# A hybrid FFN and mixer layer: the stretch between the two FFNs is dissolved into tiles 7 to 9

**Trace summary.** The page is one execution under the profiler, slowest core; times in us unless marked ns, Lnnn a source line. Parts: engine busy times, 40 slices in busy tenths (PEclk is TensorE's granted clock), DMA queues, the critical chain, the costliest instruction groups (busy, mean ns, idle before and its releaser), DMA issues.

```text
span 3127.0 us, 46486 instructions; the slowest of 8 cores (3101.2 to 3127.0 us)
## 1 busy us (share of the span) xinstructions
PE 2827.9 (90%) x12760; PEld 1277.9 (41%) x12760; DVE 1531.3 (49%) x2265; ACT 1836.0 (59%) x2998; POOL 278.0 (9%) x402
## 2 busy tenths in 40 slices
PE   7899899989899898855798999999999999999997
PEld 3344343434344343321343444444444444444443
DVE  4245555555555555475265644535435425415442
ACT  3245757566657565563766557376486586588321
POOL 1102021110202021203000000000000000000000
PEclk9999999999999999977899999999999999999998
DMA  9995756575756666424163453724524524423664
GB/s 177 229 238 166 192 166 198 156 196 160 188 165 170 179 168 180 131 90 124 59 193 97 162 183 121 227 92 147 182 82 154 166 74 148 150 72 102 206 208 145
DMA packets 177411, 488.13 MB, mean 156 GB/s; under 512 B 22856, under 2 KB 23368, under 8 KB 176328
## 3 DMA queue, kind: packets, MB, share of 16 engines
q1 hardware_dynamic: 154416, 400.15, 40.5%
q0 software_dynamic: 22176, 83.97, 13.6%
q10 hardware_dynamic: 576, 1.05, 0.1%
HBM read 438.48 MB, written 108.27 MB: 175 GB/s over the span
## 4 chain that ended last, share of the span: by engine, by line
PE 63%; DMA 12%; DVE 10%; ACT 7%; issue 6%; POOL 1%; SPq 1%; DVEq 0%; ACTq 0%; POOLq 0%
PE ps L1031 22%; PE ps L1046 17%; PE ps L1002 7%; PE ps L1011 7%; PE ps L1056 5%; DMA AR<-gu1b 5%; PE ps L1117 3%; DMA AR<-gu 2%; DMA AR<-dn 2%; DMA AR<-h 2%; DVE AR L1684 2%; DVE AR L1531 1%; DVE AR L1534 1%; PE ps L987 1%; DMA AR<-xT 1%
## 5 line engine op out<-in xcount | busy, mean ns | idle before, releaser
L1031 PE MATMUL ps<-AR 128*128 128x512 bf16 x5632 | 1369.2, 386 | 103.5 <-DMA AR<-gu1b 36.8
L1031 PEld LDWEIGHTS ps<-AR 128*128 128x128 bf16 x5632 | 552.2, 99 | 787.0 <-issue 186.0
L1228 ACT ACTIVATE AR<-ps 128x512 bf16<-128x512 f32 (+3 forms) x1152 | 623.7, 566 | 196.3 <-PE ps L1002 156.7
L1046 PE MATMUL ps<-AR 128*128 128x512 bf16 x2816 | 725.1, 381 | 13.0 <-DMA AR<-dn 7.8
L1002 PE MATMUL ps<-AR 96*128 96x512 bf16 (+4 forms) x1152 | 426.3, 370 | 61.9 <-ACT AR L1228 53.0
L1011 PE MATMUL ps<-AR 128*96 128x512 bf16 (+3 forms) x1152 | 425.7, 370 | 4.4 <-DVE AR L1687 2.3
L1046 PEld LDWEIGHTS ps<-AR 128*128 128x128 bf16 x2816 | 274.5, 98 | 328.8 <-issue 26.5
L1751 DVE SCALAR_TENSOR_TENSOR AR<-AR,ps 128x512 f32<-128x512 f32 x176 | 120.6, 685 | 405.2 <-ACT AR L1427 404.0
L1708 DVE TENSOR_TENSOR AR<-AR,ps 128x512 bf16<-128x512 f32 x176 | 120.5, 686 | 385.4 <-ACT AR L1365 233.1
L1684 DVE RECIPROCAL AR<-ps 32x512 f32<-32x512 f32 x52 | 174.4, 3354 | 241.6 <-PE ps L1011 240.8
L1188 ACT ACTIVATE AR<-ps 128x512 f32<-128x512 f32 x192 | 113.9, 593 | 209.6 <-PE ps L1117 106.3
(11 more groups left out here) (132 smaller groups left out, 2270.0 us busy)
## 6 DMA issues: line engine op xcount, KB each, us to landing
AR<-gu2b SPq DMA_DIRECT2D x176, 512.0 KB, 4.0
AR<-gu1b SPq DMA_DIRECT2D x132, 512.0 KB, 6.7
AR<-dn2b SPq DMA_DIRECT2D x128, 352.0 KB, 3.0
AR<-dn1b SPq DMA_DIRECT2D x112, 352.0 KB, 3.4
h<-AR SPq DMA_DIRECT2D x128, 256.0 KB, 4.3
AR<-h SPq DMA_DIRECT2D x128, 256.0 KB, 4.4
AR<-xT SPq DMA_DIRECT2D x116, 256.0 KB, 6.7
AR<-woutb SPq DMA_DIRECT2D x32, 512.0 KB, 4.4
```

The source lines that it names most:

```text
L1031: ins = e.matmul(ps, lhsT=Wv[:, o:o + 128], rhs=XN[kc], start=kc == 0, stop=kc == 7)
L1046: ins = e.matmul(ps, lhsT=Wv[:, o:o + 128], rhs=HID[j], start=j == 0, stop=j == 21)
L1228: e.activation(out=pt(a, t)[:, qlo:T], in_=ps[:, qlo:T], func=AF.Exp, scale=SCALE).then_inc(s_p, 1)
```

**Timings so far.**

- median of 3 runs: 3122.11 us (3118.55 to 3359.86)
- span of the profiled execution, slowest core: 3127.0 us
- spans of the 8 cores: 3101.2 to 3127.0 us, clocks 0.960 to 0.966
- TensorE busy: 2827.9 us, 90%
- VectorE busy: 1531.3 us, 49%
- ScalarE busy: 1836.0 us, 59%
- GpSimd busy: 278.0 us, 9%
- mean DMA rate: 156 GB/s
- chain that ended last: PE 63%, DMA 12%, DVE 10%, ACT 7%, issue 6%

**Task.**

```python
h = x
f = swiglu(rms_norm(h, g_ffn1_pre), w_gate1, w_up1, w_down1)
h = h + 0.5 * rms_norm(f, g_ffn1_post)
m = hybrid_mixer(rms_norm(h, g_mix_pre), positions, ...)
h = h + rms_norm(m, g_mix_post)
f = swiglu(rms_norm(h, g_ffn2_pre), w_gate2, w_up2, w_down2)
h = h + 0.5 * rms_norm(f, g_ffn2_post)
```

**Change tried.** The passage and its loop (`TAIL` as a loop, `tail_steps`) are gone; one loop over 16 tiles remains. Mixer 6 runs beside tile 7 and the first slots of tile 8, mixer 7 beside tile 8 and the first slots of tile 9, with their recurrences. Attentions 0 and 1 run in slots 3 to 11 of tiles 7 and 8, attention 2 in slots 27 to 29 of tile 8 and 0 to 7 of tile 9. Their output projections are in slots 12 to 15 in tiles 7 and 8. As the projection weights still occupy the memory, keys, values and queries of attentions 0 and 1 (and the last key block of attention 2) are loaded a pair of heads at a time into small places; attention overwrites the latent, query and key/value projection weights, which are loaded again after it, in both tiles. All heads are inverted by VectorE's reciprocal (ScalarE did 12 of them before). Tile 7 uses the tanh form of the gate, as the second FFN does, with two VectorE products. Tile 7's and 8's mixer output and the following norm use the `HI` buffers, and the residual is loaded into `HF`.

```diff
+LATE = (NT - 1, NT)
+def chain_slot(n):
+    return 12 if n in LATE else 8
+def attention_slots(a):
+    n = a + 7
+    if a < 2:
+        return [(n, s) for s in range(3, 12)]
+    if a == 2:
+        return [(n - 1, s) for s in range(27, 30)] + [(n, s) for s in range(8)]
+    return [(n - 1, s) for s in range(22, 30)] + [(n, s) for s in range(8)]
...
-ACT_HEADS = [(0, 1), (0, 3), (0, 5), (0, 7)] + [(1, h) for h in range(8)]
...
+        def streamed(a, kc):
+            return a < 2 or (a == 2 and kc >= 8)
...
+                def load_unit(a, j, t):
+                    p = unit_place(a, j, t)
+                    old = unit_there(a, j, t)
+                    if old is not None:
+                        e.wait_ge(s_pv, unit_left(a, *old))
...
+                    e.dma_start(out=unit_keys(a, p)[0:64, :, :], in_=KTd[t, 2 * j:2 * j + 2, :, :].rearrange("h p t -> p h t")).then_inc(d_un[p], 16)
+                    e.dma_start(out=unit_keys(a, p)[64:96, :, :], in_=KRd[t, :, :].unsqueeze(1).broadcast_to([32, 2, T])).then_inc(d_un[p], 16)
+                    e.dma_start(out=unit_values(a, p), in_=Vd[t, :, :, 160 * j:160 * j + 160].rearrange("s p x -> p s x")).then_inc(d_un[p], 16)
...
+                def reload_lat(a):
+                    e.wait_ge(s_pv, pairs_before(a + 1))
+                    e.wait_ge(d_pw, 16 * (7 + 3 * a))
+                    e.dma_start(out=WLAT, in_=wlat[:, :]).then_inc(d_pw, 16)
+                def reload_projections(a):
+                    e.wait_ge(s_wo, 8 * a + 8)
+                    e.wait_ge(d_pw, 16 * (8 + 3 * a))
+                    e.dma_start(out=WQ, in_=wqb[:, :]).then_inc(d_pw, 16)
+                    e.wait_ge(d_pw, 16 * (9 + 3 * a))
+                    e.dma_start(out=WKV, in_=wkvb[:, :]).then_inc(d_pw, 16)
...
+                        if n in LATE:
+                            if s == 9:
+                                load_yl(n - 7)
+                            if s == 12:
+                                reload_lat(n - 7)
+                            if s == 17:
+                                reload_projections(n - 7)
...
-                for n in range(NT):
+                for n in range(NF):
                     for s in range(SLOTS):
                         main(n, s)
-                        for i, v in active(n, s):
-                            units(i, pre_units(i, v))
-                        if s == 20 and n < NT - 1:
-                            sum_up("pre", n + 1)
-                for v in range(TAIL):
-                    for t in tail_steps(v):
-                        attention(0, t)
-                    if v in (13, 14):
-                        for c in range(4 * (v - 13), 4 * (v - 13) + 4):
-                            project_out(0, c)
...
+                        side(n, s)
```

More of the change, by code:

```diff
@@ L72, in norm_order @@
     out = [(("pre", 0), 8)]
-    for n in range(NT):
+    for n in range(NF):
+        i, a = n - 1, n - 7
         if n > 0:
-            out.append((("prem", n - 1), 8))
-        if n < NT - 1:
-            out.append((("pre", n + 1), 8))
[L78 to L85, removed]
+            out.append((("post", n - 1), 8))
+        if 0 <= i < NT:
+            out.append((("prem", i), 8))
+        if 0 <= a < NT:
+            out.append((("postm", a), 8))
+        if n < NF - 1:
+            out.append((("pre", n + 1), 8))
+        if 0 <= i < NT:
+            out += [(("q", i), 3), (("kv", i), 2)]
+    out.append((("post", NF - 1), 8))
     return out
@@ L92, with group @@
 ADD0 = {}
+def group(m):
+    return m[0] in ("q", "kv")
 for _m, _k in norm_order():
+    SQ0[_m] = sum(NSQ[x] for x in NORM if group(x) == group(_m))
+    ADD0[_m] = sum(NSQ[x] // 2 for x in NORM if group(x) == group(_m))
     NORM[_m] = len(NORM)
-    SQ0[_m] = sum(NSQ[x] for x in NORM if x != _m)
-    ADD0[_m] = sum(NSQ[x] // 2 for x in NORM if x != _m)
 def norm_before(m):
@@ L112, in residual_load @@
 def residual_load(i):
-    return 2 * i
+    return 2 * i if i < NT - 1 else 2 * i - 1
 def finish_no(kind, i):
-    if kind == "post" and i < NT:
-        return i
     if kind == "postm":
-        return NT + i if i < 2 else 7 + 2 * i
-    return 2 * i - 6 if i < NF - 1 else 23
+        return 2 * i + 7
+    return i if i < NT - 1 else 2 * i - 6 if i < NF - 1 else 23
+LATE = (NT - 1, NT)
[8 more added lines that the diff above has]
+    return [(n - 1, s) for s in range(22, 30)] + [(n, s) for s in range(8)]
 def attention_steps():
     out = {}
[L129 to L132, removed]
+    for a in range(NT):
+        slots = attention_slots(a)
+        weight = [7 if a == 2 and s >= 22 else 22 if s >= 22 else 16 for _, s in slots]
         total = 32 * (a + 1) + LAG
@@ L142, with key_units, unit_place, unit_there @@
 ATT = attention_steps()
-ACT_HEADS = [(0, 1), (0, 3), (0, 5), (0, 7)] + [(1, h) for h in range(8)]
[L148 to L154, removed]
+TG = NT - 1
+def key_units(a):
+    if a < 2:
+        return [(j, t) for j in range(4) for t in range(a + 1)]
+    return [(j, 2) for j in range(4)] if a == 2 else []
+UNIT_PLACES = ((0, 1, 2, 0), (0, 1, 2, 3, 0, 1, 2, 0), (0, 1, 0, 1))
+def unit_place(a, j, t):
+    return UNIT_PLACES[a][key_units(a).index((j, t))]
+def unit_there(a, j, t):
+    k = key_units(a).index((j, t))
+    earlier = [m for m in range(k) if UNIT_PLACES[a][m] == UNIT_PLACES[a][k]]
+    return key_units(a)[earlier[-1]] if earlier else None
+def unit_landed(a, j, t):
+    p = unit_place(a, j, t)
+    total = 0
+    for b in range(a + 1):
+        fresh = True
+        for u in key_units(b):
+            if unit_place(b, *u) == p:
+                total += 64 if fresh else 48
+                fresh = False
+                if (b, u) == (a, (j, t)):
+                    return p, total
+def unit_left(a, j, t):
+    return pairs_before(a) + 4 * (a + 1) * (2 * j + 1) + 4 * (t + 1)
+def slot_of_step(a, t):
+    return next(slot for slot in attention_slots(a) if ATT[slot][1] <= t < ATT[slot][2])
+def release_slot(a, t):
+    n, s = slot_of_step(a, t)
+    return (n, s + 1) if a == 2 and s < 29 else (n + 1, 0) if a == 2 else (n, s)
+def unit_loads():
+    out = {}
+    for a in range(3):
+        for u in key_units(a):
+            old = unit_there(a, *u)
+            if old is None:
+                slot = (a + 7, 0) if a < 2 else (NT, 24)
+            else:
+                slot = release_slot(a, unit_left(a, *old) - pairs_before(a) - 1 + LAG)
+            out.setdefault(slot, []).append(("keys", a, u))
+        for j in range(4):
+            if j < 2:
+                slot = (a + 7, 0) if a < 2 else (NT, 24)
+            else:
+                slot = release_slot(a, 4 * (a + 1) * (2 * j - 2) - 1)
+            out.setdefault(slot, []).append(("queries", a, j))
+    return out
+UNIT_LOADS = unit_loads()
 def pre_units(i, v):
     out = []
-    if v == 2:
-        out.append(("ss", "post", i))
-    if v == (14 if i < NT - 1 else 10):
+    if v == (14 if i < NT - 2 else 10):
         out.append(("ss", "prem", i))
@@ L225, in unit_order @@
-    for v in range(TAIL):
-        for t in tail_steps(v):
-            put_attention((0, 1), 0, t)
-        if v in (13, 14):
[L229 to L236, removed]
+            put((6 + h % 2,), ("pv", a, h))
@@ L237, in unit_order @@
+    for n in range(NF):
         for s in range(SLOTS):
             a, t0, t1 = ATT.get((n, s), (0, 0, 0))
-            near = t1 > t0 or (s in (20, 21) and (n, 22) in ATT)
-            banks = (0, 1, 2) if near else (0, 1, 2, 3, 4, 5)
+            near = n < NT + 2 or t1 > t0 or (s in (20, 21) and (n, 22) in ATT)
+            banks = (0, 1, 2, 3, 4, 5, 6, 7) if n == 0 else (0, 1, 2) if near else (0, 1, 2, 3, 4, 5)
+            beside = banks if n >= NT + 2 else (3, 4, 5) if (n, s) in ATT else (3, 4, 5, 6, 7)
@@ L255, in unit_order, with side_units @@
-    out.append((("ss", "post", NF - 1), (0, 1, 2)))
+                put_attention(a, t)
+            put(beside, *side_units(n, s))
+    out.append((("ss", "post", NF - 1), (0, 1, 2)))
+    return out
+def side_units(n, s):
+    out = []
+    if s == 2 and n > 0:
+        out.append(("ss", "post", n - 1))
+    if 0 <= n - 7 < NT:
+        k = s - chain_slot(n)
+        if 0 <= k < 4:
+            out += [("w", n - 7, 2 * k), ("w", n - 7, 2 * k + 1)]
+        if s == (16 if n in LATE else 13):
+            out.append(("ss", "postm", n - 7))
+    if n < NF - 1 and s == (20 if n < LATE[0] else 23 if n in LATE else 22):
+        out.append(("ss", "pre", n + 1))
+    for i, v in active(n, s):
+        out += pre_units(i, v)
@@ L401, in build @@
         II = [f32(o + 4096, T) for o in LRU0]
-        AA = [f32(o + 5120, T) for o in LRU0]
+        AA = [f32(o, T) for o in LRU0]
         GL = chunks32(83456, 2)
@@ L645, in store @@
                     e.wait_ge(s_h, 8 * finish_no(kind, i) + c + 1)
-                    e.dma_start(out=dst[:, c, ti * T:ti * T + T], in_=HF[c]).then_inc(d_o[c], 16)
+                    late = kind == "postm" and i < 2
```

(168 more changed lines are left out.)

610 lines of the change are left out of this document (235 added, 375 removed).

**Predicted.** TensorE's waits in the passage and the tile after it were taken as the loss to recover: 118 - 24 (VectorE) - 27 (loads) = 67 us, from 3122 to 3055 us, likely between 3008 and 3115 us.

**After the run.** Faster: a run takes 1.3% less time than it did.

The changed kernel is faster by 1.35%: the ratio of its time to that of the kernel before is 0.9865, with a 95% interval of 0.9848 to 0.9883, which is 42 us (37 to 47) of 3122 us. In some executions of either kernel the cores of one die run at a lower clock and take some per cent longer; the comparisons leave these out, and of the changed kernel 3077.4 and 3077.9 us remain. The profiled execution has a span of 3076.1 us (3050.1 to 3076.1 us over the cores, clocks 0.972 to 0.976) against 3127.0 us before.

The account below looks back on a forecast made before the run.

Parts of the forecast that it names:

- The bound of 118 us: Passage and next tile at 0.240 us per matmul: 91 us and another 27 us fall away, 118 us at most.
- VectorE: 24 us forecast: Tiles 7 and 8: VectorE needs 67 us in tile 7 against PE's 50, about 7 us too much in tile 8.
- the sum: VectorE, slots 3 to 11: reciprocals, head and hidden products 6.1 us a slot, plus finishes; 9 x 6.1 + 4 x 2.9 = 67 us.
- Loads: 25 to 30 us forecast: Attention-overwritten weights loaded twice more, plus streamed head pairs: an estimated 25 to 30 us paid back.
- The way to a slower kernel: Tiles 7 and 8: engines wait in order, loads arrive late, clock 0.71; 118 us paid back plus some 20, 3140 us.

**Why the prediction came out as it did.**

The forecast was 3055 us, range 3008 to 3115 us; the kernel takes 3078 us. The direction and the range held, and the gain was 42 us where 67 had been forecast. At 1.35% it lies within 2%, which had been given 0.39; the likelier forecast, faster by over 2% at 0.53, did not come true.

**The main cause.** The kernel gained because TensorE loses less time: without the passage, tile 7 and the passage together fall from 327.6 to 233.8 us, as attention 0, its output projection and the norms now stand between FFN matmuls. Only 34 us of these 94 are kept over tiles 7 to 9, where the time beyond what TensorE's columns need fell from 203 to 169 us. The largest payer is VectorE: with the reciprocals of attentions 0 to 2 replaced by a copy the kernel ran 36 us faster. Next is GpSimd's queue: with the first head-pair loads of attentions 0 and 1 issued six slots earlier it ran 16 us faster. Then come the weights that are loaded twice more: without them tiles 7 to 9 were 7.7 us shorter. With all three of these edits together it took 3012.6 and 3015.2 us, 64 us less than the changed kernel.

**The bound of 118 us.** The prediction priced the passage and the tile behind it at the 0.240 us per matmul of tile 7 before, and called the difference of 118 us the most that could be had. No kernel measured here went past it: tiles 7 to 9 with the passage took 774.0 us before, 740.1 us in the changed kernel and 675.2 us with all three edits, which is 99 us.

**VectorE: 24 us forecast, 36 measured.** The mechanism was right, the size was not. The forecast was an overrun of 17 us in tile 7, 7 us in tile 8 and nothing in tile 9; with the copy in place of the reciprocal the three tiles got 16.2, 12.6 and 7.2 us shorter. The two aren't quite the same quantity, as the copy takes 64 us of work from VectorE and TensorE still waited 23.0 us with it for VectorE's first product of the gate. Two terms were missing. Tile 9 had no term, although most of attention 2 runs there now. And the sum gave an attention slot 6.1 us, and one with two finishes (a norm's factor and the add of the residual, twice) 9.0, for the heads, the gate and the finishes alone. The trace has 10.0 and 10.7 us for two slots with finishes. From the first reciprocal's slot to the last in tile 7 the changed kernel has this row (start and end, length, busy us and instructions of TensorE, its weight loads, VectorE, ScalarE and GpSimd, granted clock, DMA share, GB/s):

```profile
1156.90:1233.50 76.60, 51.29 (x210) 22.01 (x214) 70.81 (x77) 36.61 (x66) 10.87 (x19) 0.87 0.46 128
```

TensorE is busy for 51.3 of these 76.6 us and VectorE for 70.8. Of VectorE's time the terms of the sum explain 57.5 us, eight slots of 6.1 and three pairs of finishes of 2.9; nearly all the rest, 12.8 us, is work for the recurrence of the mixer, which the sum left out. The Trainium skill, VectorE: DVE Perf Modes, section "First, the fixed hardware budget", says that a reciprocal runs as an iterated divide with a repeat count of 8; the trace can't show the repeats, but it shows a slow operation, 3.35 us against 0.68 us for a copy of the same 32x512 operand, a factor of 4.9.

**Loads: 25 to 30 us forecast, 24 shown and a wait of 14 more, and much of it by another mechanism.** The prediction put one estimate on DMA for reloads and streamed head pairs. Shown by taking the cause away are 7.7 us for the reloads and 16 us for the loads issued six slots earlier; the rest is a wait of some 14 us in the trace. The 16 us aren't the volume of data: at the top of tile 7 sixteen load commands, and of tile 8 eighteen, of 0.5 to 0.8 us each, stood in GpSimd's in-order stream ahead of its rotary adds, and TensorE waited 9.9 and 11.2 us at the end of a chain of three engines. With these loads issued earlier the wait of 9.9 us was 3.2 us. The Trainium skill, Perfetto Trace Analysis, section "DMA Instruction — SWDGE (GPSIMD)", says that such a command's end in the profile is the end of generating descriptors and not of moving the data; that agrees with the trace, where the 1.5 MB load of the latent weights occupies GpSimd for 0.54 us and lands 15.1 us after its issue. The third part is a wait of 12.6 to 15.4 us in every core for the first score of attention 2, whose loads GpSimd issued at 1557 to 1569 us on the slowest core and which began at 1584 us. GpSimd had been idle for 32.8 us ahead of them, until a projection matmul of TensorE that still needed the buffer, and the last command's value block landed 16 us after its issue, just before the first score. Giving these loads three more slots made tile 8 20.3 us shorter and tile 9 27.9 us longer, so the wait is real but isn't to be had by moving the attention.

**What was not forecast: 13 us before tile 7.** The single loop also moved two ScalarE steps ahead of the gate in tiles 1 to 6. The kernel before, with this order alone changed, ran 14 us (7 to 21) faster. By the traces 7.3 of the 12.7 us before tile 7 are this order; the other 5.4 us were not taken apart, and TensorE's shorter waits for weight blocks there (19.2 us with the order alone, 13.1 us in the changed kernel, core 0) could be it. Errors on both sides met: 84 us paid back in tiles 7 to 9 instead of 51, against 13 us that nobody counted.

**The way to a slower kernel** in the prediction was a clock of 0.71 in tiles 7 and 8. It read 0.92 and 0.93 on the slowest core and 0.92 to 0.94 on the others; TensorE's longest wait in any core was 10.0 us in tile 7 and 15.4 us in tile 8, with FFN matmuls between the waits.

What stays open: with all three edits, tiles 7 to 9 still take 104 us more than their columns need; TensorE's waits in them are 17 us for the keys of attention 2, 19 us for VectorE's product of the gate and 15 us for ScalarE's exponentials. How much of those would vanish alone was not tried, and neither was what the tanh form costs in tile 7.

**What to carry to other kernels.**

When work that had a stretch of its own is moved beside dense work, price every slot for every engine with all that runs in it, also the tails of other stages, and in every tile that receives work; here 2.7 us less for each of 24 heads gave back 36 us. Count DMA commands as work of the engine that issues them: put them where nothing behind them in that engine's order is being waited for. And look outside the stage too: reordering two steps on an engine that seemed to have time was worth 14 of 3122 us.

**What the runs showed of the hardware.**

A DMA command holds GpSimd for 0.53 us with the smallest pattern (8 KB) and for 0.77 us with the value blocks (160 KB in short rows), so its count and its pattern set the price and not its size: the 1.5 MB load took 0.54 us. That load landed after 15.1 us. The Trainium skill, DMA: Bandwidth & Descriptors, section "Anatomy of one DMA — SWDGE (gpsimd) path", fits such a transfer with 2.0 us plus its bytes over 436 GB/s, an estimate of 5.6 us for 1.5 MB (9.2 us if the float32 source is counted); with the FFN's weight blocks in flight it was 15.1 us, and the measurement decides.

After one such wait TensorE ran at its lower clock. A group of PE's timeline in tile 7 of the changed kernel, behind a wait of 5.5 us:

```profile
1227.89 3.57 PE L1197 MATMUL ps<-AR 128*128 128x512 bf16 x8 [5.47 <-DVE AR L1835]
```

That is 0.45 us a matmul, at a granted clock of 0.50 from 1227.9 to 1231.4 us, the lower level of 1.2 GHz. At 2.4 GHz 24 matmuls took 5.18 us, 0.216 us each, and 8 of them would take 1.73 us. So this wait cost some 1.8 us more than its length.
